# Two-layer attention and mixture-of-experts kernel: who scales the softmax probabilities of each attention step

**Profile.** How to read it: one execution, slowest core, us unless ns; L and a number is a source line. 1 busy time by engine, 2 the same in 40 slices (tenths; PEclk the granted TensorE clock), 3 DMA queues, 4 the chain that set the end, 5 groups by cost and what they waited for, 6 DMA issues and landing times.

```text
span 1736.6 us, 21695 instructions
## 1 busy us (share of the span) xinstructions
PE 1620.6 (93%) x8238; PEld 1350.3 (78%) x8238; DVE 1238.9 (71%) x978; ACT 1043.5 (60%) x921; POOL 96.1 (6%) x68
## 2 busy tenths in 40 slices
PE   8978898999797899789999999999999999999994
PEld 8876686888697767578888888888888888888883
DVE  4454465454654455668888888898888888888985
ACT  4545444333345453357777777777777777777772
POOL 1021100000001220100000000000000000000000
PEclk8989998999898999899999999999999999999997
DMA  8521454554352224569999999999999999999990
GB/s 289 207 99 72 148 194 149 190 194 146 135 191 90 98 93 174 209 240 389 358 382 384 360 387 374 366 391 375 372 379 373 375 383 364 392 368 375 397 367 28
DMA packets 68814, 471.37 MB, mean 271 GB/s; under 512 B 8018, under 2 KB 8178, under 8 KB 14608
## 3 DMA queue, kind: packets, MB, share of 16 engines
q1 hardware_dynamic: 62784, 450.73, 68.3%
q0 software_dynamic: 5824, 19.73, 4.2%
q10 hardware_dynamic: 144, 0.07, 0.0%
HBM read 460.00 MB, written 10.49 MB: 271 GB/s over the span
## 4 chain that ended last, share of the span: by engine, by line
PE 86%; DVE 7%; ACT 4%; issue 2%; POOL 0%; DMA 0%; ACTq 0%; DVEq 0%; POOLq 0%
PE ps L637 27%; PE ps L638 26%; PE ps L639 26%; DVE lo L1895 1%; PE ps L1069 1%; ACT hi L1417 1%; PE ps L834 1%; PE ps L846 1%; PE ps L820 1%; ACT pbuf L1287 1%; ACT hi L1175 1%; DVE x L1784 1%; DVE x L1787 1%; DVE stats L1685 1%; DVE pbuf L1674 1%
## 5 line engine op out<-in xcount | busy, mean ns | idle before, releaser
L1895 DVE TENSOR_TENSOR lo<-raw,hi 128x2048 fp32r<-128x2048 f32 x335 | 763.1, 2291 | 114.3 <-ACT hi L1417 113.9
L1417 ACT ACTIVATE hi<-raw 128x2048 fp32r<-128x2048 f32 x333 | 636.8, 1917 | 127.4 <-PE ps L639 127.4
L637 PE MATMUL ps<-hi,yTh 128*128 128x512 f32 (+1 forms) x1024 | 393.7, 387 | 5.9 <-DVE lo L1895 3.3
L638 PE MATMUL ps<-lo,yTh 128*128 128x512 f32 (+1 forms) x1024 | 387.0, 381 | 0.0
L639 PE MATMUL ps<-hi,yTl 128*128 128x512 f32 (+1 forms) x1024 | 386.9, 380 | 0.0
L1517 DVE TENSOR_TENSOR lo<-raw,hi 128x2048 fp32r<-128x2048 f32 (+2 forms) x73 | 158.8, 2182 | 114.9 <-ACT hi L1175 113.5
L1175 ACT ACTIVATE hi<-raw 128x2048 fp32r<-128x2048 f32 (+2 forms) x95 | 174.3, 1841 | 92.6 <-PE ps L639 89.5
L637 PEld LDWEIGHTS ps<-hi,yTh 128*128 128x128 f32 (+1 forms) x1024 | 187.8, 183 | 45.7 <-DVE lo L1895 4.5
L639 PEld LDWEIGHTS ps<-hi,yTl 128*128 128x128 f32 (+1 forms) x1024 | 187.8, 183 | 39.1
L638 PEld LDWEIGHTS ps<-lo,yTh 128*128 128x128 f32 (+1 forms) x1024 | 187.9, 184 | 35.6
L637 PE MATMUL ps<-hi,hTh 128*128 128x512 f32 x536 | 211.2, 394 | 3.3 <-DVE hTl L1918 1.8
(11 more groups left out here) (222 smaller groups left out, 1450.6 us busy)
## 6 DMA issues: line engine op xcount, KB each, us to landing
raw<-in_expert_stream SPq DMA_DIRECT2D x336, 1024.0 KB, 7.2
raw<-in_stream SPq DMA_DIRECT2D x87, 1024.0 KB, 4.8
raw<-in_stream SPq DMA_DIRECT2D x4, 576.0 KB, 10.7
lng<-in_ln_g POOLq DMA_DIRECT2D x4, 512.0 KB, 4.4
lng<-in_ln_b POOLq DMA_DIRECT2D x4, 512.0 KB, 5.4
raw<-in_stream SPq DMA_DIRECT2D x4, 512.0 KB, 3.3
acc_rows<-qk POOLq DMA_DIRECT2D x2, 1024.0 KB, 10.5
bias_rows<-ptb POOLq DMA_DIRECT2D x1, 1536.0 KB, 36.3
```

The lines of the kernel that those rows point to most:

```text
L637: pe.matmul(out, stat_h, mov_h, start=start, stop=False, skip_group_check=True)
L638: pe.matmul(out, stat_h, mov_l, start=False, stop=False, skip_group_check=True)
L1417: act.activation(hi[:, unit.n % CONV, :], raw[:, unit.n % RAW, :], ACT.Copy).then_inc(S.hi_ready, 1)
L1895: dve.tensor_tensor(lo[:, s, :], raw[:, unit.n % RAW, :], hi[:, s, :].bitcast(F32), ALU.subtract).then_inc(S.lo_ready, 1)
```

**Starting point.**

| | before |
|---|---|
| time, median of 3 | 1736.38 us |
| profiled execution: its own time / span | 1738.38 / 1736.6 us |
| TensorE matmuls (PE) busy | 1620.6 us (93%) |
| VectorE (DVE) busy | 1238.9 us (71%) |
| ScalarE (ACT) busy | 1043.5 us (60%) |
| GpSimd (POOL) busy | 96.1 us (6%) |
| the scalings on POOL, line 551 | 24: 12 of 512 elements, 17.9 us; 12 of 1024 elements, 33.6 us |
| granted TensorE clock, mean | 0.959 |

**Reference program.**

```python
def masked_softmax(s, mask, axis):
    s = jnp.where(mask, s.astype(jnp.float32), NEG_INF)
    s = s - s.max(axis=axis, keepdims=True)
    e = jnp.where(mask, jnp.exp(s), 0.0)
    return e / jnp.maximum(e.sum(axis=axis, keepdims=True), 1e-30)
...
# nsa_attention: the selected and the window branch, each gated, heads in two groups
p_s = masked_softmax(s_s, vis_s, (-2, -1))
o_s = jnp.einsum('bhgqnl,bhqnld->bqhgd', p_s.astype(v_g.dtype), v_g)
p_w = masked_softmax(s_w, vis_w, -1)
o_w = jnp.einsum('bhgqk,bkhd->bqhgd', p_w.astype(v_wb.dtype), v_wb)
return gb[..., 0:1] * o_c + gb[..., 1:2] * o_s + gb[..., 2:3] * o_w
...
# forgetting_attention
p = masked_softmax(s, key_pos[None, :] <= t[:, None], -1)
return jnp.einsum('bhqk,bkhd->bqhd', p.astype(v.dtype), v)
```

**Patch.** Of the four maps of a step POOL now scales maps 0 and 1, and VectorE scales maps 2 and 3 as soon as the factors are written. VectorE's part has a semaphore of its own, for which TensorE waits ahead of the transposes of map 2.

```diff
--- before.py
+++ after.py
@@ -333,8 +333,9 @@
             sem("lln_set"), sem("logf_set"))
         cs_exp, cs_prob, pct_turned, pct_set, cs_sub = (
             sem("cs_exp"), sem("cs_prob"), sem("pct_turned"), sem("pct_set"), sem("cs_sub"))
-        s_ready, s_taken, negmax_set, exp_done, norm_set, p_scaled = (
-            sem("s_ready"), sem("s_taken"), sem("negmax_set"), sem("exp_done"), sem("norm_set"), sem("p_scaled"))
+        s_ready, s_taken, negmax_set, exp_done, norm_set, p_scaled, p_scaled_dve = (
+            sem("s_ready"), sem("s_taken"), sem("negmax_set"), sem("exp_done"), sem("norm_set"), sem("p_scaled"),
+            sem("p_scaled_dve"))
         pt_ready, pt_copied, o_ready, y_hi, y_lo = (
             sem("pt_ready"), sem("pt_copied"), sem("o_ready"), sem("y_hi"), sem("y_lo"))
         sig_set, merged_set = sem("sig_set"), sem("merged_set")
@@ -547,8 +548,9 @@
                     nk = P * (t + 1)
 
                     pool.wait_ge(norm_set, N_ATT * L + u + 1)
-                    pu = pbuf[:, u % 2, :, 0:nk]
-                    pool.tensor_tensor(pu, pu, free(norm_col(u), [[1, MAPS], [0, nk]]), ALU.mult).then_inc(p_scaled, 1)
+                    pu = pbuf[:, u % 2, 0:MAPS // 2, 0:nk]
+                    pool.tensor_tensor(pu, pu, free(norm_col(u), [[1, MAPS // 2], [0, nk]]), ALU.mult)\
+                        .then_inc(p_scaled, 1)
 
             small_loads(0)
 
@@ -841,6 +843,8 @@
                     pe.wait_ge(p_scaled, a0 + u + 1)
                     wait(pe, pt_copied, a0 + u)
                     for m in range(MAPS):
+                        if m == MAPS // 2:
+                            pe.wait_ge(p_scaled_dve, a0 + u + 1)
                         for j in range(t + 1):
                             bank, c = divmod(m * (t + 1) + j, 4)
                             mm = pe.transpose(ps[:, 6 + bank, c * P:(c + 1) * P], pbuf[:, u % 2, m, j * P:(j + 1) * P],
@@ -1700,6 +1704,11 @@
                     else:
                         ins = dve.reciprocal(st[:, 8:12], st[:, 4:8])
                     ins.then_inc(norm_set, 1)
+                    dve.wait_ge(norm_set, a0 + u + 1)
+                    nk = P * (t + 1)
+                    pu = pbuf[:, u % 2, MAPS // 2:MAPS, 0:nk]
+                    dve.tensor_tensor(pu, pu, free(st[:, 10:11], [[1, MAPS // 2], [0, nk]]), ALU.mult)\
+                        .then_inc(p_scaled_dve, 1)
 
                 def out_lo(u):
                     dve.wait_ge(y_hi, a0 + u + 1)
```

**Estimate beforehand.** TensorE's in-order program sets attention's pace, with stalls where a chain through VectorE and ScalarE returns late. 1736.4 - 1.7 (shorter stalls) + 0.1 (VectorE's added work) = 1734.8 us, range 1732.3 to 1737.3 us.

**Outcome.** The edit hardly moved the run time (-0.21%).

The changed kernel takes 1733.91 us, the median of 22 runs (1730.83 to 1735.72). The kernel before took 1737.43 us in the same series (22 runs, 1735.27 to 1740.45). The ratio is 0.9979, with a 95% interval of 0.9972 to 0.9985: some 3.6 us faster, between 2.6 and 4.9.

A forecast was written before the change was run, and what follows sets the result against it.

The forecast's parts named there:

- only one per layer matters, at the second step: Attention: of 24 POOL scalings only two held matmuls up, 14.5 us in all; the other 22 are off the path.
- POOL's half of the maps would still end last: Each attention step: VectorE's half takes about 0.68 us and starts at the same moment, so POOL's half ends last.
- each of the two would save 0.85 us, 1.7 us in all: Second step of each layer: POOL's scaling falls from 2.80 to 1.95 us; the wait for the factors stays.
- 1.95 us for half the maps: POOL's time for 512 elements with a split beside it; 1.04 us with VectorE idle would save 3.5 us in all.
- VectorE's added work a price of 0.1 us: Attention: VectorE's 24 added operations mostly fit its idle time; 0.1 us is taken off the gain.
- its 13: VectorE in attention: 12 added operations of about 0.68 us and 12 of about 0.4, 13 us in all.
- the tight place: Small step, split at 120.20 us: 0.34 us idle before the scores; added 0.4 us fits or costs a tenth or two per layer.
- The way to the other side: Half of VectorE's 13 us reaches scores or splits TensorE waits for: 1741.2 us; chance 0.11 for slower by over 0.2%.
- The term that it had, the stall: TensorE's 7.3 us stall at each layer's second attention step shortens by 0.85 us, 1.7 us in all.

**Why the number was right and its explanation one part short.**

**The main cause of the measured 3.6 us is where code stands, not who scales.** The change puts 24 more instructions into VectorE's program. Near the end VectorE jumps over an unused second pass of the experts. Behind that jump it then idled 2.88 us before the change and 0.54 us after, 2.3 us less. With 24 empty instructions at the start of VectorE's program, and every scaling on POOL as before, the kernel took 1734.01 us for 1737.11, a ratio of 0.9985 (0.9976 to 0.9994). By the ratios that is 2.6 us of the 3.6, without any of the change's work; the interval leaves 1.0 to 4.2 us. The 2.3 us less of waiting in the profiles lie in the same range. The idle time of VectorE ahead of its first operation behind the jump went by the number of instructions added: 3.85 and 3.89 us with none, 4.08 us with 2, 1.55 us with 22, and 1.56 us in all three kernels with 24. That it is the fetch of code is an inference, as the profile names no releaser, and its instruction transfers name no engine. Before, two of them start inside the wait (1719.33 to 1722.21 us), at 1719.9 and 1720.3 us. After the change the first behind the jump starts at 1714.54 us, only 0.05 us ahead of the operation at 1714.59 us and 1.0 us long, so the operation can't have waited for it. With the empty instructions alone none starts between the jump at 1716.81 us and the operation at 1717.35 us. By the Trainium skill, page "Runtime: NRT & Kernel Launch", section "Instruction fetch mechanics", an engine fetches its code ahead in order and in large blocks, and a taken branch to code outside of the blocks that it holds has to wait for a fetch. The trace fits that, with 2.3 us for the difference; which code VectorE held at its jump no run shows.

**The prediction said that of 24 scalings only one per layer matters, at the second step.** Right, as far as the runs tell. With all but these two divided, layer 1's attention took 129.77 us for 129.75, and that kernel gained no more (1734.68 us for 1737.12, a ratio of 0.9986) than the empty instructions alone. With only these two divided and 22 empty instructions the ratio was that of the changed kernel, 0.9979 (0.9966 to 0.9991), in runs that scatter widely. That POOL's half of the maps would still end last held too: VectorE's half was done at 88.84 us, POOL's at 89.74 us.

**It said that each of the two would save 0.85 us, 1.7 us in all.** Too small for the stall itself, by a wrong picture of how POOL and VectorE meet. It took 1.95 us for half the maps, from a scaling with a split beside it. In fact the two engines take turns by whole instructions here, where both read two operands from SBUF. Before, POOL waited for the split of 1.22 us and then needed about 1.75 us for 1024 elements. Now it waits for VectorE's scaling of 0.69 us and then needs 0.90 us for 512. The split comes third, and its own time grows from 1.22 to 2.06 us. So the scaling took 1.54 us, and the stall was 1.27 us shorter per layer. With the split made to wait for POOL, POOL did all 1024 elements in 1.89 us instead of 2.80. By the Trainium skill, page "SBUF — State Buffer", section "Who interferes with whom", a VectorE operation with two inputs in SBUF and a GpSimd operation that reads SBUF lock each other out for a whole instruction, and whoever comes first goes first. The trace agrees, with these numbers.

**It did not have the clock in its sum.** It counted the whole shortening of the stall as gain. In layer 1 at most a third of it was left. There TensorE ran at 1.2 GHz when the stall ended, and its clock rose to 2.4 GHz 7.6 us after the start of POOL's scaling, before the change and after. So a shorter stall made the work at 1.2 GHz longer. In each row: stretch, length, busy time of PE (and number), of PEld, DVE, ACT and POOL, then the granted clock of TensorE (1.00 is 2.4 GHz), DMA share and GB/s. From the end of the scaling to the rise of the clock and a stretch behind it, before:

```profile
546.60:551.30 4.70, 4.65 (x22) 4.65 (x23) 0.20 (x2) 2.61 (x3) 0.00 (x0) 0.50 0.47 195
551.50:553.30 1.80, 1.80 (x23) 1.67 (x23) 0.51 (x3) 1.80 (x7) 0.00 (x0) 1.00 0.00 0
```

and after the change:

```profile
540.55:546.50 5.95, 5.95 (x28) 5.95 (x29) 2.77 (x6) 3.92 (x11) 0.00 (x0) 0.50 0.61 229
546.60:548.00 1.40, 1.40 (x21) 1.26 (x22) 0.91 (x4) 1.40 (x1) 0.77 (x1) 1.00 0.00 0
```

TensorE worked 1.25 us longer at half the clock, which by an estimate from these rows loses half of that, 0.6 us. The next stretch bears it out: from the third to the fourth scaling it took 10.77 us for 10.22, and 10.77 and 10.78 us in the two kernels with only the second step of each layer divided.

Further on the clock fell in other places than before. Between the scalings of the sixth and seventh step the changed kernel lost 1.61 us (8.43 us before, 10.04 after). The granted clock there, before:

```profile
582.00:590.00 8.00, 7.80 (x48) 6.15 (x50) 2.79 (x7) 3.18 (x11) 2.54 (x1) 1.00 0.35 131
```

and after the change:

```profile
576.00:586.00 10.00, 9.25 (x44) 7.10 (x46) 4.72 (x9) 3.59 (x11) 1.54 (x1) 0.83 0.31 105
```

TensorE ran part of the second stretch at 1.2 GHz and all of the first at 2.4 GHz. From the seventh scaling to the load of the router most of it came back (68.22 us for 69.60). With only the second step divided and 22 empty instructions neither happened: 8.45 us there, at full clock, and 70.10 us behind it. What decides between the two is not settled. TensorE's idle time ahead of the stretch does not: it was 1.45 us before and 1.76 us after, but 1.75 us also with all but the second step divided, where the stretch took 8.46 us.

In sum layer 1's attention took 129.36 us (525.18 to 654.54 us) for 129.75, and 129.44 and 129.51 us in the two kernels with only the second step divided. So 0.2 to 0.4 us were left of 1.27. Layer 0 can't be read that way from single traces. From its first to its last scaling the kernel before took 116.58 us and the one with the empty instructions alone 114.55, with the same attention.

Whether the shorter stall is worth anything net is not shown. With only the second step divided the kernel took 1735.58 us for 1737.12, a ratio of 0.9992 (0.9983 to 1.0001). By the ratios it brought 0.0007 beside the other divided steps (0.9979 for 0.9986) and 0.0006 beside the empty instructions (0.9979 for 0.9985), but there the medians say the opposite (1735.08 and 1734.01 us). When the stall was cut by 0.9 us in the other way, with the split held back, the time did not fall (1.0006, 0.9997 to 1.0015).

**It gave VectorE's added work a price of 0.1 us.** About right in price, wrong in amount. VectorE's scalings are 8.3 and 5.1 us, and the 44 splits of 1024 elements grew by 12.8 us, which the prediction did not have: 26 us in all, twice its 13 (24.7 us more of busy time, as some overlap). At the tight place the step from the fifth to the sixth scaling grew by 0.11 us (7.33 to 7.44), in both layers. The way to the other side, in which half of the added work reaches TensorE, did not come about.

So the 3.6 us have two terms where the prediction had one. The forecast was 1.6 us under a kernel before of 1736.38 us; in the series with the changed kernel that one took 1737.43. So its 1734.8 us lies 0.9 us from the measured 1733.91 us, but its gain is 2.0 us too small: part of the closeness is luck. The term that it had, the stall, came to some 1.4 us net (1.6 forecast), within a measurement that does not exclude zero; it sized the stall too small (0.85 us per layer for 1.27) and left out what the clock takes of it, and the two errors go against each other. The term of 2.3 us, the wait behind the jump, it did not have. The step that failed is that it looked for the effect of 24 added instructions only in the time that they run.

**What to carry to other kernels.**

A gain of a few microseconds in a long program with jumps can come from where the added instructions push the code behind them. To tell, put as many empty ones where the engine is idle, change nothing else, and time that. Look at the first operation behind each taken jump in both profiles; an idle time put down to "issue" that changes there is no work that the change saved. A stall that gets shorter may be paid back where TensorE then works longer at the low clock, so look at the granted clock behind it. And where GpSimd and VectorE both read two tensors from SBUF, price the pair one after the other in the order in which they start, not side by side.

**What the runs showed of the hardware that was not expected.**

- VectorE's idle time across its jump, the load of the flag included, differed by 2.3 to 2.5 us with the number of instructions ahead in its program: 3.85 to 4.08 us in three kernels with 0 or 2 more, 1.55 to 1.56 us in four with 22 or 24 more.
- Behind layer 1's stall TensorE's clock rose from 1.2 to 2.4 GHz 7.6 us after the start of POOL's scaling, whether the stall ended 1.27 us earlier or not (551.4 us before, 546.5 us after the change).
- The recorded duration of a VectorE operation holds its wait for POOL: a split of 1024 elements is 1.22 us alone, 1.63 us behind a POOL scaling of 256 elements and 2.06 us behind one of 512.
- POOL multiplied 1024 fp32 elements per partition in 1.89 us and 512 in 1.04 us with no VectorE operation running beside it; VectorE needs 0.69 us for 512.
